# MLA loads queued by first use, retention's weights ahead of its states, the latent root one group later, and throw-away products in the tail

**Trace summary.** One profiled execution on the slowest core, in us unless ns is written; L12 is line 12 of the kernel. 1 busy time (PEld: TensorE's weight loads), 2 busy tenths in 40 slices (PEclk: granted clock), 3 DMA queues, 4 the chain that ended last, 5 costly groups with the idle time before them and its releaser, 6 DMA issues.

```text
span 1647.6 us, 24814 instructions
## 1 busy us (share of the span) xinstructions
PE 1619.5 (98%) x9396; PEld 1562.7 (95%) x9396; DVE 817.6 (50%) x972; ACT 624.5 (38%) x775; POOL 268.1 (16%) x247
## 2 busy tenths in 40 slices
PE   9999999979999999999999999999999999999997
PEld 9999999958999999999999999798989899999997
DVE  6544344744364444445444444574747485444333
ACT  6333323354343443224444222434333354444321
POOL 0111122431021110221111022202020212111031
PEclk9999999989999999999999999999999999999998
DMA  7444344554144443444444345556565754444342
GB/s 194 128 127 127 112 125 136 184 168 131 43 125 125 125 124 108 123 138 128 127 127 127 105 123 173 203 200 229 186 242 172 247 181 129 124 125 127 107 129 84
DMA packets 344030, 236.42 MB, mean 143 GB/s; under 512 B 8432, under 2 KB 313264, under 8 KB 343856
## 3 DMA queue, kind: packets, MB, share of 16 engines
q1 hardware_dynamic: 343840, 235.75, 47.6%
q10 hardware_dynamic: 144, 0.04, 0.0%
HBM read 214.82 MB, written 20.94 MB: 143 GB/s over the span
## 4 chain that ended last, share of the span: by engine, by line
PE 93%; DVE 2%; DMA 2%; ACT 1%; SPq 1%; issue 1%; POOL 0%; DVEq 0%; POOLq 0%; ACTq 0%
PE bank L141 26%; PE bank L143 26%; PE bank L142 26%; PE bank L1399 1%; PE bank L1401 1%; PE bank L1400 1%; PE bank L884 1%; PE bank L1466 1%; PE bank L1436 1%; DMA RAW<-w_o_mla_dram 1%; PE bank L1507 1%; ACT WH L128 1%; DMA RAW<-w_ffn_up_dram 1%; PE bank L859 1%; PE bank L749 1%
## 5 line engine op out<-in xcount | busy, mean ns | idle before, releaser
L128 ACT ACTIVATE WH<-RAW 128x2048 fp32r<-128x2048 f32 (+2 forms) x197 | 333.0, 1693 | 581.3 <-PE bank L143 542.3
L135 DVE TENSOR_TENSOR WL<-RAW,WH 128x2048 fp32r<-128x2048 f32 (+2 forms) x197 | 402.4, 2044 | 286.8 <-ACT WH L128 286.2
L141 PE MATMUL bank<-XH,WH 128*128 128x384 f32 x1376 | 462.9, 336 | 0.5 <-DVE WL L135 0.5
L143 PE MATMUL bank<-XH,WL 128*128 128x384 f32 x1376 | 459.9, 334 | 0.0
L142 PE MATMUL bank<-XL,WH 128*128 128x384 f32 x1376 | 459.7, 334 | 0.0
L141 PEld LDWEIGHTS bank<-XH,WH 128*128 128x128 f32 x1376 | 258.3, 188 | 4.7 <-issue 2.7
L142 PEld LDWEIGHTS bank<-XL,WH 128*128 128x128 f32 x1376 | 258.3, 188 | 1.0
L143 PEld LDWEIGHTS bank<-XH,WL 128*128 128x128 f32 x1376 | 258.3, 188 | 0.0
L143 PE MATMUL bank<-AH,WL 128*128 128x384 f32 x704 | 235.1, 334 | 0.0
L141 PE MATMUL bank<-AH,WH 128*128 128x384 f32 x704 | 235.1, 334 | 0.0
L142 PE MATMUL bank<-AL,WH 128*128 128x384 f32 x704 | 235.1, 334 | 0.0
(11 more groups left out here) (256 smaller groups left out, 1768.0 us busy)
## 6 DMA issues: line engine op xcount, KB each, us to landing
RAW<-w_ffn_gate_dram SPq DMA_DIRECT2D x86, 512.0 KB, 4.0
RAW<-w_ffn_up_dram SPq DMA_DIRECT2D x86, 512.0 KB, 5.2
RAW<-w_ffn_down_dram SPq DMA_DIRECT2D x64, 384.0 KB, 4.0
RAW<-w_ret_in_dram SPq DMA_DIRECT2D x48, 512.0 KB, 4.8
RAW<-w_ffn_down_dram SPq DMA_DIRECT2D x64, 320.0 KB, 3.3
st<-state_ret_dram SPq DMA_DIRECT2D x32, 512.0 KB, 7.0
new_state_sample_dram<-st SPq DMA_DIRECT2D x32, 512.0 KB, 6.6
RAW<-w_ret_out_dram SPq DMA_DIRECT2D x16, 512.0 KB, 4.1
```

Source lines behind the costliest of these rows:

```text
L128: ins = act.activation(dst(WH), src, ACT.Copy)
L135: ins = dve.tensor_tensor(dst(WL), src, dst(WH).bitcast(F32), ALU.subtract)
L141: pe.matmul(ps, wh, xh, start=first, stop=False)
L143: return pe.matmul(ps, wl, xh, start=False, stop=last)
```

**Timings so far.**

| | before |
|---|---|
| time, median of 3 runs | 1647.11 us (1646.57 to 1650.85) |
| the profiled execution's own time | 1649.67 us |
| its span | 1647.6 us |
| TensorE (PE) busy | 1619.5 us, 98% |
| VectorE (DVE) busy | 817.6 us, 50% |
| ScalarE (ACT) busy | 624.5 us, 38% |
| GpSimd (POOL) busy | 268.1 us, 16% |
| granted TensorE clock, mean of the core | 0.994 |
| HBM traffic over the span | 143 GB/s |

**Task.**

```python
def mla_project(h, pos, w_dq, q_norm, w_uq, w_dkv, kv_norm):
    cq = rmsnorm(h @ w_dq, q_norm)
    q = (cq @ w_uq).reshape(b, s, MLA_HEADS, QK_NOPE + QK_ROPE)
    q_nope, q_pe = q[..., :QK_NOPE], rope(q[..., QK_NOPE:], pos)
    kv = h @ w_dkv
    ckv = rmsnorm(kv[..., :KV_LORA], kv_norm)
    kpe = rope(kv[..., KV_LORA:], pos)
...
for i in range(DEPTH):
    xp = ffn_half(xp, *f1); xs = ffn_half(xs, *f1)
    if i % N_MIXERS == 0:      # MLA: project, attend (w_uk, w_uv), @ w_o
        mp, c_p, r_p = mla_prompt(hp, pos_p, *mw)
        ms, c_s, r_s = mla_sample(hs, pos_s, cache_ckv[j], cache_kpe[j], *mw)
    else:                      # retention: project, chunk with state, @ w_out
        mp, s_p = ret_prompt(hp, pos_p, *rw)
        ms, s_s = ret_sample(hs, pos_s, state_ret[j], *rw)
    xp = xp + mp; xs = xs + ms
    xp = ffn_half(xp, *f2); xs = ffn_half(xs, *f2)
y_prompt, y_sample = rmsnorm(xp, norm_final), rmsnorm(xs, norm_final)
```

**Patch.** Five things, apart from one another in time:

- Start: chunk 2 is split behind all eight squares and their sum, no longer in the middle of them.
- MLA loads: `w_uv` goes ahead of the `w_uq` chunks, `w_uk` behind the first of them; `w_ukT` and the first two streams' cached keys go behind the second chunk of `w_o`. TensorE waits for each of them where it is first used.
- MLA order on ScalarE and VectorE: the latent root (`m_sskv`, `m_rkv`) comes one group later and behind that group's split, the scaling of the latent tiles one group later and ahead of that group's split; in the last group the rope work comes ahead of the split.
- Retention, head 0: each weight chunk is queued ahead of the two states that were ahead of it.
- Tail: five 128x128 products whose result nobody reads while TensorE waits for the last square, and four while it waits for the root.

```diff
--- before.py
+++ after.py
@@ -246,9 +246,8 @@
             for p in range(PAIRS_X):
                 piece_hi(act, 1, p)
             for k in range(KD):
-                if k == KD // 2:
-                    split_hi(act, 2, 0, 1, SLOT)
                 act.activation(Y[:, k, :] if k else acc[:, :], X[:, k, :], ACT.Square).then_inc(sem("sq" if k else "acc"), 1)
+            split_hi(act, 2, 0, 1, SLOT)
             split_hi(act, 3, 1, 1, SLOT)
             norm_root_act(act, 0)
 
@@ -264,11 +263,10 @@
             for p in range(PAIRS_X):
                 piece_lo(dve, 1, p)
             for k in range(1, KD):
-                if k == KD // 2:
-                    split_lo(dve, 2, 0, SLOT)
                 dve.wait_ge(sem("sq"), k)
                 dve.wait_ge(sem("acc"), k)
                 dve.tensor_tensor(acc[:, :], acc[:, :], Y[:, k, :], ALU.add).then_inc(sem("acc"), 1)
+            split_lo(dve, 2, 0, SLOT)
             norm_root_dve(dve, 0)
             split_lo(dve, 3, 1, SLOT)
 
@@ -505,12 +503,17 @@
         def end_pe(pe):
 
             sums = norm_ps[:, T:T + TT]
+            def keep_busy(n):
+                for _ in range(n):
+                    pe.matmul(gate_ps[0][:, 0:P], ones[:, :], ones[:, :], start=True, stop=True)
             pe.wait_ge(sem("acc"), KD * N_NORMS - 1)
+            keep_busy(5)
             pe.wait_ge(sem("sq_last"), 1)
             for t in range(TT):
                 pe.matmul(sums[:, t:t + 1], acc[:, t * P:(t + 1) * P], ones[:, 0:1], start=True, stop=False)
                 mm = pe.matmul(sums[:, t:t + 1], sq[:, 1, t * P:(t + 1) * P], ones[:, 0:1], start=False, stop=True)
             mm.then_inc(sem("sum_done"), 1)
+            keep_busy(4)
             for t in range(TT):
                 pe.wait_ge(sem("y_spread"), t + 1)
                 mm = pe.matmul(misc_ps[:, t * P:(t + 1) * P], ones[:, :], spread[:, t, :], start=True, stop=True)
@@ -625,17 +628,19 @@
                 sp.wait_ge(multiplied, c)
                 sp.dma_start(mtab[:, :], a["c_mla"]).then_inc(sem("mtab_in"), 16)
                 load(sp, c + 2, c % 2, [(first, wdkv[:, :, P:2 * P]), (second, wdkv[:, :, LR - P:LR])])
+                sp.dma_start(wuv[:, :, :], a["w_uv"][0].rearrange("(k p) h n -> p k (h n)", p=P)).then_inc(sem("wuv_in"), 16)
                 for g in range(4):
                     load(sp, c + 3 + g, (c + 3 + g) % 2, [((0, 2 * UQ), wuq[:, 0:2, g * UQ:(g + 1) * UQ]),
                                                           ((2 * UQ, 3 * UQ), wuq[:, 2:3, g * UQ:(g + 1) * UQ])])
-                sp.dma_start(wuk[:, :, :], a["w_uk"][0].rearrange("(k p) h n -> p k (h n)", p=P)).then_inc(sem("wuk_in"), 16)
-                sp.dma_start(wukT[:, :, :], a["w_ukT"]).then_inc(sem("wukT_in"), 16)
-                sp.dma_start(wuv[:, :, :], a["w_uv"][0].rearrange("(k p) h n -> p k (h n)", p=P)).then_inc(sem("wuv_in"), 16)
-                for b in range(2):
-                    self.load_keys(sp, b)
+                    if g == 0:
+                        sp.dma_start(wuk[:, :, :], a["w_uk"][0].rearrange("(k p) h n -> p k (h n)", p=P)).then_inc(sem("wuk_in"), 16)
                 for g in range(KD // 2):
                     load(sp, c + 7 + g, (c + 7 + g) % 2, [(first, wo[:, :, 2 * g * P:(2 * g + 1) * P]),
                                                           (second, wo[:, :, (2 * g + 1) * P:(2 * g + 2) * P])])
+                    if g == 1:
+                        sp.dma_start(wukT[:, :, :], a["w_ukT"]).then_inc(sem("wukT_in"), 16)
+                        for b in range(2):
+                            self.load_keys(sp, b)
                 self.sp_attention(sp)
 
             def load_keys(self, sp, b):
@@ -737,9 +742,7 @@
 
             def pe_prompt(self, pe):
                 pe.wait_ge(sem("ident_in"), 16)
-                pe.wait_ge(sem("wuk_in"), 16)
                 pe.wait_ge(sem("wuv_in"), 16)
-                pe.wait_ge(sem("wukT_in"), 16)
                 pe.wait_ge(sem("m_ckvT"), KV)
                 pe.wait_ge(sem("m_rope"), 3)
                 pe.wait_ge(sem("m_proj"), 18)
@@ -756,6 +759,8 @@
                     mm.then_inc(sem("m_tok_turned"), 1)
 
                 def keys(h):
+                    if h == 0:
+                        pe.wait_ge(sem("wuk_in"), 16)
                     if h >= 2:
                         pe.wait_ge(sem("m_kn"), h - 1)
                     for t in range(KV):
@@ -811,6 +816,7 @@
                     ps = (gate_ps[0], gate_ps[1], up_ps[0], up_ps[1])[i]
                     if i == 0:
                         pe.wait_ge(sem("m_kn"), MLA_HEADS)
+                        pe.wait_ge(sem("wukT_in"), 16)
                     if i >= 2:
                         pe.wait_ge(sem("m_exp"), 2 * (MLA_HEADS - 3 + i))
                     for t in range(KV):
@@ -923,9 +929,12 @@
                         act.activation(cqh[:, t, :], cq[:, t, :], ACT.Copy, scale=gain(Q_GAIN + t)).then_inc(sem("m_cqh"), 1)
                 swap(0)
                 for q in range(3, 7):
-                    self.look_act(act, q)
+                    if q < 6:
+                        self.look_act(act, q)
                     swap(q - 2)
-                    if q == 3:
+                    if q == 6:
+                        self.look_act(act, q)
+                    if q == 4:
                         act.wait_ge(sem("m_var_kv"), 2)
                         act.activation(rkv[:, :], var[:, 0:T], ACT.Sqrt).then_inc(sem("m_rkv"), 1)
                 act.wait_ge(sem("m_rope"), 3 + 3 * 4)
@@ -1068,15 +1077,16 @@
                            .then_inc(sem("m_proj"), 1)
                         if part == 0:
                             turned_by_sin(g)
-                    self.look_dve(dve, q)
-                    if g == 0:
-                        root("m_sskv", "m_var_kv", KV_LORA)
-                    if g == 1:
+                    if g == 2:
                         dve.wait_ge(sem("m_rkv"), 1)
                         for t in range(KV):
                             dve.scalar_tensor_tensor(ckvT[:, t, :], ckv[:, t, :], gain(KV_GAIN + t), rkv[:, :],
                                                      ALU.mult, ALU.mult).then_inc(sem("m_ckvT"), 1)
-                turned_by_sin(4)
+                    if g == 3:
+                        turned_by_sin(4)
+                    self.look_dve(dve, q)
+                    if g == 1:
+                        root("m_sskv", "m_var_kv", KV_LORA)
 
                 def mixed(b):
                     dve.wait_ge(sem("m_smixed"), b + 1)
@@ -1325,8 +1335,8 @@
                 sp.dma_start(rturn[:, :, :], a["c_rtab"].rearrange("p (e n) -> p e n", e=2)).then_inc(self.stored[2], 16)
                 load_table(0)
                 for q in range(2, self.PER):
+                    load_weights(0, q)
                     load_states(0, self.ORDER[2 * q - 4:2 * q - 2])
-                    load_weights(0, q)
                 with sp.Fori(1, RET_HEADS) as h:
                     for q in range(3):
                         load_weights(h, q)
```

**Predicted.** TensorE was taken as the bound, busy 98% of the span, so only its idle gaps and slow stretches could be won. MLA 5.3 + start 0.4 + retention 0 + tail 1.1 = 6.8 us gave 1640.3 us, range 1637.5 to 1643.5.

**After the run.** About level: a run takes 0.35% less time than it did.

| | before | after |
|---|---|---|
| time, median | 1647.11 us (first three runs), 1649.71 us (all runs beside the changed kernel) | 1643.22 us (1642.31 to 1643.69, 8 runs) |
| ratio of the times | | 0.9965, 95% interval 0.9954 to 0.9976 |
| span of the profiled execution | 1647.6 us | 1640.5 us |
| its own time | 1649.67 us | 1642.31 us |
| granted TensorE clock, mean | 0.994 | 0.997 |

The change makes the kernel faster by 0.35% (0.24 to 0.46%), which is 5.8 us of 1649.7 us (4.0 to 7.6). The two profiled executions lie 7.1 us apart, at the upper end of that. The median lies 2.9 us above the forecast of 1640.3 us. The medians of the runs beside each other, 1649.71 and 1643.22 us, lie 6.5 us apart. The ratio leaves out one slow execution of the kernel before, of 2293.3 us.

What follows compares the result with a forecast made beforehand.

Steps and rivals of the forecast that it cites:

- the term for MLA: MLA, gap ahead of the first value product: w_o lands earlier, product starts near 336.4 instead of 341.65, gain 5.3 us.
- the root's new place: MLA, latent root one group later: might make VectorE the limit of the last two groups, so that MLA gives 2 us.
- case of no gain: Whole kernel: late w_uq chunks or VectorE leave MLA 2 us, throw-away products cost what they give; 1644.5 us; same 0.15.
- The term for the start: Start: the 0.6 us wait for acc goes, less some 0.2 us for a later split; gain 0.4 us.
- Retention gave nothing, as forecast: Retention, 1.1 us wait at L1399: follows a split behind the norm's root and a table load, not a transfer; gain 0.
- The term for the tail: Tail: held clock saves about 1.5 us in sums and broadcast, products may overrun gaps by 0.4 us; 1.1 us net.

**Why the forecast had the direction right and the size of its parts wrong.**

**The main cause of the gain is the order of MLA's loads.** Before the change the first chunk of w_o was queued behind w_uk, w_ukT, w_uv and two streams' cached keys, 4.25 MB in all. Its split on ScalarE waited 7.92 us for the transfer, VectorE's queue stood behind that split, and TensorE stood still for 9.0 us ahead of MLA's value products (those with w_uv). With only the loads requeued the split waited for nothing and the kernel took 0.9978 of its time before (0.9968 to 0.9988), about 3.6 us less, of the 5.8 us (4.0 to 7.6) that the whole change won. With only the new order of work on ScalarE and VectorE it took 1.0003 (0.9994 to 1.0013). The forecast named this cause.

The Trainium skill, "DMA: Bandwidth & Descriptors", section "Queues, rings and completion order", says that on each DMA engine the descriptors of a queue are consumed in ring order. The trace of the kernel before agrees: the first chunk of w_o, issued at 321.28 us behind those transfers, let its split begin only at 335.41 us, and with the new order nothing waited for it.

**The step that failed is the term for MLA, 5.3 us.** The forecast laid VectorE's queue of one execution end to end in the new order and let the first value product start at 336.4 us instead of 341.65. It started at 336.83 us. That this looks close is luck: 0.91 us of it came from the earlier start of the whole kernel. Counted from the start of the reciprocal of MLA's first root (that of its query norm), the first value product moved from 33.16 to 29.25 us, by 3.9 us. The largest item of the rest is VectorE's half of the w_o split, which was put at 2.3 us and took 3.08 us. The value products behind it then took 0.93 us less, which the forecast did not count, so that the first w_o product was drained (read out of its bank by VectorE) 4.8 us earlier in this pair of traces.

The pair also flatters the change, because the gap of the execution that was read was a long one. In two other kernels with the same old MLA code the first w_o product was drained at 128.35 and 127.55 us after MLA's first root instead of 129.51; against those the changed kernel's 124.71 us are 3.6 and 2.8 us. A gap that ends with a transfer has the scatter of that transfer: from the root to the split of w_o there passed 26.92 us in the trace that the forecast rested on, and 25.5 to 25.8 us in the three others with the old loads. Whole executions scatter too: the spans of 40 executions of the kernel before, run beside the experiments, ran from 1643.3 to 1648.7 us with a median of 1645.75 us, and the one read for the forecast was 1647.6 us long.

**The new order of work got no term of its own; it costs about 1 us where TensorE waits.** The forecast named the root's new place as a danger in its case of no gain, but priced only the new order and did not lay the old one beside it. With everything changed but the order, and with the loads alone changed, the first value product starts 28.28 us after MLA's first root; with the order too, 29.25 us. In the changed kernel VectorE stands still for 0.79 us, waiting for ScalarE's half of the last w_uq split, and the root follows behind it, in a stretch where VectorE has work without a pause up to the last group's drains. In its old place the root stands ahead of that split, and VectorE has no such pause there. The w_o split took 3.08 us there against 2.45 us with the old order; why is open. The 0.9 us wait of TensorE that the move removes only lengthens the standstill behind it. How much each of these gives was not tried. What the order costs the whole kernel is not settled: the ratios to the kernel before, 0.9965 with it and 0.9962 without it, are not told apart, though the times without it (1641.02 to 1642.43 us, on another chip) lie mostly below those with it (1642.31 to 1643.69 us).

**The clock was left out of MLA's term.** TensorE's clock fell from 1.00 to 0.50 (2.4 to 1.2 GHz) in the gap and stayed there into the value products, which took 9.70 us before and 8.77 us after. That is 0.93 us of the 4.8 us in MLA. The stretch of the value products before, then after (length, busy us (instructions) of PE, PEld, DVE, ACT, POOL, then the granted clock, DMA share, GB/s):

```profile
341.65:351.35 9.70, 9.70 (x17) 4.22 (x18) 2.77 (x2) 3.66 (x7) 9.21 (x8) 0.73 0.99 263
```

```profile
336.83:345.60 8.77, 8.77 (x17) 3.93 (x18) 3.61 (x2) 5.56 (x8) 7.70 (x8) 0.81 0.43 118
```

Read in slices of 0.5 us, the clock rose again at 346.87 and at 340.19 us, so it was at half speed for 5.2 us of the first stretch and for 3.4 us of the second. In all eight kernels traced, the length of these products less half of the low time is 7.1 us, so the clock accounts for the whole difference. With 20 throw-away products in the gap of the changed kernel it still fell, and the value products took 8.80 us.

**The term for the start, 0.4 us, was too small.** The two traces give 0.91 us. The 0.6 us wait for the norm's sum went as forecast, but the 0.2 us that a later split of chunk 2 was to cost did not appear: TensorE did not wait for it. The rest, some 0.3 us, lies within the scatter of the start: with the old start the reciprocal of MLA's first root began between 308.30 and 308.93 us in four traces, with the new one between 307.42 and 307.91 us in four; the means lie 0.96 us apart.

**Retention gave nothing, as forecast.** The 1.1 us wait for the first value weights is there before and after. Its split stands behind the norm's root and a table load on ScalarE, and no transfer is waited for.

**The term for the tail, 1.1 us, holds for some executions only.** It was to come from throw-away products that keep the clock up. From the last feed-forward drain to the scaling of the output the two traces differ by 1.23 us. But with the loads alone changed, and not one throw-away product, the same stretch took 4.59 us against 4.53 us with the products and 5.76 us before. The clock simply did not fall in that execution, after the same standstill of 1.30 us. By these traces the throw-away products win 1.0 to 1.2 us where the clock falls without them (5.76 us, and 5.56 us with the new order alone) and 0.06 us where it does not. The tail alone gave a ratio of 0.9995 (0.9986 to 1.0004), about 0.8 us, and its interval includes no change.

The Trainium skill, "TensorE: Matmul & The Clock Gate", section "What's actually happening", says that the window in which the chip watches TensorE is free-running and does not start with the kernel, so that the moment of a change varies from run to run. The traces fit that, with a clock of 0.50 in one tail and 1.00 in the other behind equal standstills; what sets the moment was not tried.

**The base.** The forecast subtracted 6.8 us from a median of three runs, 1647.11 us. The runs beside the changed kernel had a median of 1649.71 us, those beside the experiments 1647.80 and 1648.32 us. With a scatter of 5 us in the kernel before, its own level is uncertain by as much as the terms that were summed: in ratios the change won 5.8 us, against that first median only 3.9 us. The forecast's case of no gain, 2 us from MLA and 0.4 us from the start, adds up to 1644.7 us and not to 1644.5.

What stays open: how the 5.8 us divide in an average execution. The parts measured by themselves, 3.6 us for the loads alone and 0.8 us for the start, retention's loads and the tail together, have intervals of some 1.6 us to either side.

**What to carry to other kernels.**

A transfer is due when the first engine behind it in program order needs it, not when its data are used: here a 1 MB chunk needed early was queued behind 4.25 MB needed later, and VectorE and TensorE stood behind its split on ScalarE. When such a gap is priced from one trace, it is priced with that execution's transfer and clock; read a second execution, or compare that execution's span with the median of all, before its full length is put into a sum. Once the transfer is out of the way, lay the queue of the next engine in line end to end for the old order and for the new one, because the one that held before may be the better.

**What the runs showed of the hardware.**

- Behind a standstill of TensorE of 1.85 us its clock fell to 0.50 some 0.4 us after work had begun again, while in another execution one of 1.30 us in the tail left it at 1.00, and in a third the same 1.30 us was followed by a fall. In the one run that filled most of a gap with throw-away products the fall came later and was not prevented: the value products took 8.80 us with the gap filled up to its last 1.85 us, 8.77 us without.
- The same 16 passes of the value products took 8.77 to 10.04 us in eight traces; less half of the time at 0.50 within them (3.4 to 5.9 us) it is 7.1 us in each. The pairs of low time and length, in us: 3.36 and 8.77, 3.41 and 8.80, 3.42 and 8.80, 4.38 and 9.28, 5.07 and 9.62, 5.22 and 9.70, 5.73 and 9.95, 5.90 and 10.04.
- VectorE took 2.55 us for the reciprocal of a 128x384 fp32 tile and 0.55 us for a product of two such tiles.
- Two kernels with the same 4.1 us standstill ahead of the value products ran them in 8.80 and 9.62 us. The stretches behind show why: in the first the clock was still at 1.00 through the whole standstill, in the second it had fallen within it and stayed low longer.

The standstill and the products behind it (length, busy us (instructions) of PE, PEld, DVE, ACT, POOL, then the granted clock, DMA share, GB/s), of the kernel with the loads alone changed and then of the one with everything but the order:

```profile
333.10:337.20 4.10, 0.00 (x0) 0.02 (x1) 3.20 (x6) 2.83 (x4) 3.94 (x3) 1.00 0.99 374
337.20:346.00 8.80, 8.79 (x17) 3.90 (x18) 2.99 (x2) 3.55 (x7) 8.37 (x7) 0.81 1.16 320
```

```profile
332.10:336.20 4.10, 0.01 (x1) 0.04 (x1) 3.20 (x6) 2.82 (x4) 3.94 (x3) 0.78 0.87 338
336.20:345.70 9.50, 9.50 (x17) 4.10 (x18) 2.98 (x2) 3.61 (x7) 9.01 (x8) 0.73 1.16 324
```

- The mean granted clock of an execution goes with its span. Of the 40 executions of the kernel before, those at 0.996 had a median span of 1644.2 us, those at 0.994 one of 1646.6 us; 0.002 less in the mean is half speed for 0.4% of the span, 6.6 us, which costs up to 3.3 us where TensorE has work. So most of the scatter of the kernel before may be its clock's; that is an estimate from these means, and no run set the clock by itself.
